# Moving small gate and head steps between the half-blocks of a weight pipeline

## The chip, the cores and the metric

The kernel runs on one core of one Trainium2 chip. The metric is the device time of one execution in microseconds (us), as the median of several runs. Engines: TensorE (PE) multiplies, ScalarE (ACT), VectorE (DVE) and GpSimd (POOL) work on tiles, SyncE (SP) issues most of the loads.

## What is computed

The reference is two model blocks on 256 tokens of width 2048, all in float32. The first block has a pooling mixer, a gated recurrence, cross-attention to a memory and a mixture of 16 experts. The change touches only the second block, which has two layers of this form:

```python
u = rms_norm(x, norm_g)
p = u @ w_in                                  # 2048 x 12304
qk, v, o, z_a, ig, fg, xb, z_b = split(p)
# mLSTM part: 8 heads, chunkwise in the reference
h = mlstm(silu(conv(qk)), v, ig, fg)
h = h * sigmoid(o)                            # then normalised per head
y_a = norm_per_head(h) * head_norm_g * silu(z_a)
# gated linear recurrence
xc = conv(xb) + b
r = sigmoid(xc @ w_a + b_a); i = sigmoid(xc @ w_x + b_x)
log_a = -8 * r * softplus(-lam)
h_b = scan(exp(log_a), xc * i * sqrt(1 - exp(2 * log_a)))
y_b = h_b * silu(z_b)
x = x + concat(y_a, y_b) @ w_out              # 4096 x 2048
```

## The kernel before

**Units and halves.** Every large product is cut in units of 512 output columns. A unit takes all 2048 rows of its weight block as eight halves of 256 rows. SP loads the weights (`raw`), two halves in one DMA. Each operand is split in two float32r parts: ACT copies a half to `w_hi` (line 1220), DVE subtracts to get `w_lo` (line 1716), and PE multiplies three products per tile (`hi*hi`, `hi*lo`, `lo*hi`). `w_hi` and `w_lo` have four slots each, so ACT may be up to four halves ahead of PE: the `w_hi` of half h waits until PE has finished half h-4 (`used`), and PE's half h waits for its `w_lo` (`lo_done`). A unit's result lands in one of two pairs of PSUM banks (`pairs`). Units of `mm_features` have 24 matmuls of 256 columns a half, units of `mm_tokens` 12 of 512.

**Hooks and slots.** All other work is written by hand between the halves. On PE, `hooks={i: f}` of `unit` calls f right behind half i. On ACT and DVE, `work(todo)` runs the functions in `todo[i]` ahead of the engine's own half i. An engine works in program order, so a function that waits for a semaphore at slot i holds up the split of half i and all later ones.

**The stages of a layer.** Units in order: `lru` (8, features), `qk` (4, features), `wb` (4, tokens), `voz` (12, tokens, three for each pair of heads j), `wa` (4, tokens). `m_` counts the first 16.

- `lru_gates(l, j, a)` (line 964, 16 matmul records for each a) multiplies the convolved block with `w_a` and `w_x` behind halves 0 and 2 of unit 2j+2. On ACT in the same unit stand `z_silu(j)`, `sigmoids(j)` (line 1551, eight activations, waits for the second `lru_gates`) and `exps(j)` (lines 1559 and 1561, eight activations). GpSimd multiplies `xc*Ib` (line 1172) once the sigmoids are done, and `Ab*Ab` (line 1174) after `exps`. In the unit behind it follow `one_minus_a2`, `root`, `pad_copy`, `recur`, four `conv_tile` on DVE ahead of halves 4 to 7, `y_hi` and `y_lo`.
- In the `voz` units of pair j: `decay` on PE behind half 0 of the first unit, `decays` on DVE, `weights` on ACT, `weigh` on DVE (line 2254), `numerators`, `head_values`. The finished heads of pair j-1 are gated (`head_gate`), turned by `turn_heads` on PE (line 1036, eight transposes), split by `head_hi` on ACT (line 1672, four activations) and by `head_lo` on DVE (line 2303, four instructions).
- For the last pair, `turn_heads(l, 3)`, `head_hi(3)` and `head_lo(l, 3)` lie in the first `wa` unit. That product reads the heads from `b_hi` and `b_lo`, and its PE half 6 waits for `mh_lo`, which `head_lo` of pair 3 raises:

```python
unit(pc(U[f"wa{l}"] + n), H[f"wa{l}"] + n * HALVES, n % 2, mm_tokens, b_hi, b_lo,
     need={0: (mh_lo, 4 * l + 3), 6: (mh_lo, 4 * l + 4)} if n == 0 else {},
```

Of the kernel before, what the change touches and what calls it, by code (L numbers as in the profile page):

```python
# [91 lines left out]
def program(nc, t, out):  # L92
    with ExitStack() as ctx:
# [311 lines left out]
        for l in (None, 0, 1):  # L405
            for name in (("norm_mix", "norm_xattn", "norm_mem", "norm_ffn", "pool_scale", "lb0", "lb1",
# [4 lines left out]
                n = 64 if "conv" in name and l is not None else \  # L411
# [177 lines left out]
        def _(pe):  # L589
# [88 lines left out]
            for c in range(4):  # L678
# [5 lines left out]
                 hooks={i: (lambda c=i - 4: turn(1, c, xs_first)) for i in range(4, 8)})  # L684
# [117 lines left out]
            for j in range(XHEADS):  # L802
                hooks = {}
# [237 lines left out]
            for l in range(LAYERS):  # L1041
                for c in range(4):
                    turn(4 + l, c, xs_late)
                for n in range(8):
                    hooks = {}
                    if n >= 2 and n % 2 == 0:
                        j = n // 2 - 1
                        hooks = {0: (lambda j=j: lru_gates(l, j, 0)), 2: (lambda j=j: lru_gates(l, j, 1))}
                    unit(pc(U[f"lru{l}"] + n), H[f"lru{l}"] + n * HALVES, n % 2, mm_features, a_hi,
                         a_lo, need=ready(4 + l) if n == 0 else {}, hooks=hooks)  # L1050
                for n in range(4):
                    hooks = {}
                    if n == 0:
                        hooks = {0: lambda: lru_gates(l, 3, 0), 2: lambda: lru_gates(l, 3, 1)}
                    unit(pc(U[f"qk{l}"] + n), H[f"qk{l}"] + n * HALVES, n % 2, mm_features, a_hi,
                         a_lo, hooks=hooks)
                for n in range(4):
                    hooks = {0: {1: lambda: if_gates(l)}, 1: {}, 2: {1: lambda: cols_turn(l)}, 3: {}}[n]
                    unit(pc(U[f"wb{l}"] + n), H[f"wb{l}"] + n * HALVES, n % 2, mm_tokens, b_hi, b_lo,
                         need={0: (lru_lo, 4 * (l + 1))} if n == 0 else {}, hooks=hooks)  # L1060
                for j in range(4):
                    for r in range(3):
                        n = 3 * j + r
                        hooks = {}
                        if r == 0:
                            hooks = {0: lambda: decay(l, j)}
                            if j:
                                hooks[6] = lambda: turn_heads(l, j - 1)
                        if r == 2:
                            hooks = {0: lambda: numerators(l, j)}  # L1070
                        unit(pc(U[f"voz{l}"] + n), H[f"voz{l}"] + n * HALVES, n % 2, mm_tokens, a_hi,
                             a_lo, hooks=hooks)
                for n in range(4):
                    unit(pc(U[f"wa{l}"] + n), H[f"wa{l}"] + n * HALVES, n % 2, mm_tokens, b_hi, b_lo,
                         need={0: (mh_lo, 4 * l + 3), 6: (mh_lo, 4 * l + 4)} if n == 0 else {},
                         hooks={3: lambda: turn_heads(l, 3)} if n == 0 else {})


        @block.gpsimd
# [115 lines left out]
        def _(act):  # L1195
# [324 lines left out]
            def lru_unit(l, m_):  # L1520

                todo = {i: [] for i in range(9)}
                names = [(f"lru{l}", i) for i in range(8)] + [(f"qk{l}", i) for i in range(4)] + \
                        [(f"wb{l}", i) for i in range(4)]

                def pad_copy(i):

                    name, n = (f"lru{l}", 2 * i) if i < 4 else (f"qk{l}", i - 4)
                    u = U[name] + n
                    done(name, n)  # L1530
                    c = 8 * l + i
                    if c:
                        act.wait_ge(conv_ok, c)
                    if i == 0:
                        act.wait_ge(xp_zero, l + 1)
                    read(a.activation(XP[:, :, CONV_W - 1:], bank4(u), ACT.Copy), u)

                def z_silu(j):
                    n = 4 * l + j
                    if n:  # L1540
                        act.wait_ge(lru_lo, n)
                    silu_features(f"lru{l}", 2 * j + 1, Zb)

                def sigmoids(j):
                    n = 4 * l + j
                    act.wait_ge(gates_mm, n + 1)
                    if n:
                        act.wait_ge(lru_lo, n)
                    for dst, b, name in ((Rb, 0, "b_a"), (Ib, 2, "b_x")):
                        for k in range(4):  # L1550
                            m = a.activation(dst[:, k, :],
                                             misc[:, b + k // 2, (k % 2) * S:(k % 2 + 1) * S],
                                             ACT.Sigmoid, bias=col(f"{name}{l}", 4 * j + k))
                    m.then_inc(gates_ok, 1)

                def exps(j):
                    act.wait_ge(gates_ok, 4 * l + j + 1)
                    for k in range(4):
                        a.activation(Ab[:, k, :], Rb[:, k, :], ACT.Exp,
                                     scale=lam_c[:, l, 4 * j + k:4 * j + k + 1])  # L1560
                        m = a.activation(Tb[:, k, :], Rb[:, k, :], ACT.Tanh,
                                         scale=lam_p[:, l, 4 * j + k:4 * j + k + 1])
                    m.then_inc(at_ok, 1)

                def root(j):
                    act.wait_ge(om_ok, 4 * l + j + 1)
                    a.activation(Tb, Tb, ACT.Sqrt).then_inc(sq_ok, 1)

                def y_hi(j):
                    act.wait_ge(y_ok, 4 * l + j + 1)  # L1570
                    a.activation(b_hi[:, 4 * j:4 * j + 4, :], Zb, ACT.Copy).then_inc(lru_hi, 1)

                def qk_silu(n):
                    act.wait_ge(conv_ok, 8 * l + 4 + n + 1)
                    dst = (qm, km)[n // 2]
                    a.activation(dst[:, 4 * (n % 2):4 * (n % 2) + 4, :], xc, ACT.Silu)\
                     .then_inc(qk_ok, 1)

                if m_ <= 7 and m_ % 2 == 1:
                    todo[3].append(lambda: pad_copy(m_ // 2))  # L1580
                if 9 <= m_ <= 12:
                    todo[3].append(lambda: pad_copy(4 + m_ - 9))
                if 2 <= m_ <= 8 and m_ % 2 == 0:
                    j = m_ // 2 - 1
                    todo[3].append(lambda: z_silu(j))
                    todo[6].append(lambda: sigmoids(j))
                    todo[7].append(lambda: exps(j))
                if 3 <= m_ <= 9 and m_ % 2 == 1:
                    j = (m_ - 3) // 2
                    todo[2].append(lambda: root(j))  # L1590
                    todo[7].append(lambda: y_hi(j))
                if 10 <= m_ <= 13:
                    todo[1].append(lambda: qk_silu(m_ - 10))
                return todo
# [8 lines left out]
            for l in range(LAYERS):  # L1603
# [80 lines left out]
                        todo[4].append(rows_2)  # L1684
                    work(todo)
                for j in range(4):
                    todo = {5: [lambda: weights(j)]}
                    if j:
                        todo[3] = [lambda: z_copy(j - 1)]
                    work(todo)  # L1690
                    todo = {3: [lambda: v_copy(j)]}
                    if j:
                        todo[2] = [lambda: head_hi(j - 1)]
                    work(todo)
                    work({3: [lambda: o_copy(j)], 5: [lambda: den_abs(j)]})
                work({3: [lambda: z_copy(3)], 7: [lambda: head_hi(3)]})
                for j in range(3):
# [6 lines left out]
        def _(dve):  # L1704
# [611 lines left out]
            for l in range(LAYERS):  # L2316
                renorm(4 + l, 5 + l, f"norm{l}")
                for m_ in range(16):
# [23 lines left out]
                    if m_ == 14:  # L2342
                        def cols_out():
                            dve.wait_ge(col_t, l + 1)
                            v.tensor_copy(uecol.rearrange("p g t h -> p (g t h)"), misc[:, 2, 0:32])\
                             .then_inc(col_ok, 1)
                        todo[5].append(cols_out)
                    work(todo)
                for j in range(4):
                    todo = {4: [lambda: decays(l, j)], 7: [lambda: weigh(l, j)]}  # L2350
                    if j:
                        todo[1] = [lambda: head_norms(l, j - 1)]
                        todo[4].insert(0, lambda: head_gate(l, j - 1))
                    else:
                        todo[3] = [lambda: add_unit(f"wb{l}", 3)]
                    work(todo)
                    work({3: [lambda: head_lo(l, j - 1)]} if j else {})
                    work({6: [lambda: head_values(l, j)]})
                work({1: [lambda: head_norms(l, 3)], 4: [lambda: head_gate(l, 3)],
                      7: [lambda: head_lo(l, 3)]})  # L2360
# [32 lines left out]
```

## Time and profile before

| | |
|---|---|
| median of 3 runs | 3187.81 us (3185.97 to 3190.95) |
| the profiled execution, its own time | 3185.97 us |
| its span in the trace | 3184.3 us |
| PE busy | 2980.9 us (94%) |
| DVE busy | 1930.0 us (61%) |
| ACT busy | 1633.2 us (51%) |
| POOL busy | 174.3 us (5%) |
| mean granted clock of TensorE | 0.971 of full speed |
| the first layer's gate, qk and wb units | about 1590 to 1998 us of the span |
| its voz units | about 1998 to 2280 us |

A granted clock of 1.00 is 2.4 GHz, 0.50 is 1.2 GHz; a stretch that holds both shows a mean. PE is the engine that is busy nearly all the time; ACT and DVE idle 49% and 39% of the span and run ahead of it as far as the four slots allow.

### The profile page before, as it was taken

To read this page: it belongs to the slowest core of one execution; us is meant where nothing else is said; L and a number is where in the kernel's file an instruction comes from. 1 tells how busy PE (TensorE), PEld (TensorE's weight loads), DVE (VectorE), ACT (ScalarE), POOL (GpSimd) and SP (SyncE) were. 2 spreads that over 40 slices of the span, in tenths; PEclk is the share of its full clock that TensorE was granted. 3 is DMA by queue.
4 is the path that set the end of the run, shared out by engine and by line. 5 is a ranking of instruction groups with operands and counts; after the bars stand their busy time and mean duration, and the time that the engine had idled before them with its cause. 6 is when DMAs were issued, how large, how long until landed. Compare 5 with 4: busy or idle time off the path is not lost.

```text
span 3184.3 us, 41295 instructions
## 1 busy us (share of the span) xinstructions
PE 2980.9 (94%) x16783; PEld 2602.2 (82%) x16783; DVE 1930.0 (61%) x2211; ACT 1633.2 (51%) x1926; POOL 174.3 (5%) x111
## 2 busy tenths in 40 slices
PE   3799999998979999999699999999989999999998
PEld 3798998787767777777599998888869999888886
DVE  3558544433458897879657585555545758555554
ACT  4454444333347676767655544454444555445443
POOL 0403100000000000000001100000000110000000
PEclk8899999999969999999899999999999999999999
DMA  4454656443629898989555455555545545555553
GB/s 149 146 161 145 210 184 241 170 159 120 200 73 355 285 357 282 357 287 357 185 196 173 148 197 177 180 172 183 180 142 180 173 164 186 183 177 174 181 183 134
DMA packets 322887, 629.31 MB, mean 198 GB/s; under 512 B 18425, under 2 KB 28178, under 8 KB 321298
## 3 DMA queue, kind: packets, MB, share of 16 engines
q1 hardware_dynamic: 319776, 617.03, 57.1%
q10 hardware_dynamic: 2642, 8.67, 0.7%
q8 instruction: 133, 2.18, 0.3%
q0 software_dynamic: 288, 1.05, 0.1%
q14 instruction: 48, 0.39, 0.0%
HBM read 619.36 MB, written 7.34 MB: 197 GB/s over the span
## 4 chain that ended last, share of the span: by engine, by line
PE 71%; DVE 10%; ACT 7%; DMA 6%; issue 5%; ACTq 0%; POOL 0%; DVEq 0%; SPq 0%; POOLq 0%
PE pairs L596 14%; PE pairs L598 13%; PE pairs L597 13%; PE pairs L606 8%; PE pairs L608 7%; PE pairs L610 7%; DVE w_lo L1716 5%; ACT w_hi L1220 2%; DMA raw<-in_w_gate_dram 2%; DMA raw<-in_w_up_dram 2%; PE misc L964 2%; DMA raw<-in_w_down_dram 1%; PE misc L864 1%; PE misc L707 1%; PE misc L909 1%
## 5 line engine op out<-in xcount | busy, mean ns | idle before, releaser
L1716 DVE TENSOR_TENSOR w_lo<-raw,w_hi 128x1024 fp32r<-128x1024 f32 x1136 | 1405.6, 1259 | 944.7 <-ACT w_hi L1220 937.7
L1220 ACT ACTIVATE w_hi<-raw 128x1024 fp32r<-128x1024 f32 x1136 | 1178.5, 1057 | 988.9 <-PE pairs L598 584.4
L606 PE MATMUL pairs<-a_hi,w_hi 128*128 128x256 f32 x2176 | 631.9, 290 | 59.8 <-DVE w_lo L1716 59.7
L608 PE MATMUL pairs<-a_lo,w_hi 128*128 128x256 f32 x2176 | 621.8, 286 | 0.0
L610 PE MATMUL pairs<-a_hi,w_lo 128*128 128x256 f32 x2176 | 621.4, 286 | 0.0
L596 PE MATMUL pairs<-w_hi,a_hi 128*128 128x512 f32 x1536 | 608.0, 396 | 8.0 <-DVE w_lo L1716 7.2
L598 PE MATMUL pairs<-w_hi,a_lo 128*128 128x512 f32 x1536 | 598.3, 390 | 0.0
L597 PE MATMUL pairs<-w_lo,a_hi 128*128 128x512 f32 x1536 | 598.2, 389 | 0.0
L606 PEld LDWEIGHTS pairs<-a_hi,w_hi 128*128 128x128 f32 x2176 | 424.0, 195 | 70.0 <-issue 36.4
L596 PE MATMUL pairs<-w_hi,b_hi 128*128 128x512 f32 x1024 | 409.6, 400 | 22.3 <-DVE w_lo L1716 19.1
L608 PEld LDWEIGHTS pairs<-a_lo,w_hi 128*128 128x128 f32 x2176 | 424.4, 195 | 0.5
L610 PEld LDWEIGHTS pairs<-a_hi,w_lo 128*128 128x128 f32 x2176 | 423.7, 195 | 0.0
L598 PE MATMUL pairs<-w_hi,b_lo 128*128 128x512 f32 x1024 | 400.2, 391 | 0.0
L597 PE MATMUL pairs<-w_lo,b_hi 128*128 128x512 f32 x1024 | 400.1, 391 | 0.0
L596 PEld LDWEIGHTS pairs<-w_hi,a_hi 128*128 128x128 f32 x1536 | 288.4, 188 | 79.8 <-DVE w_lo L1716 20.5
L598 PEld LDWEIGHTS pairs<-w_hi,a_lo 128*128 128x128 f32 x1536 | 288.3, 188 | 60.7
L597 PEld LDWEIGHTS pairs<-w_lo,a_hi 128*128 128x128 f32 x1536 | 288.6, 188 | 58.4 <-issue 0.7
L596 PEld LDWEIGHTS pairs<-w_hi,b_hi 128*128 128x128 f32 x1024 | 193.0, 189 | 74.5 <-DVE w_lo L1716 20.8
L597 PEld LDWEIGHTS pairs<-w_lo,b_hi 128*128 128x128 f32 x1024 | 193.3, 189 | 40.9 <-issue 2.9
L598 PEld LDWEIGHTS pairs<-w_hi,b_lo 128*128 128x128 f32 x1024 | 192.9, 188 | 41.1
L661 PE MATMUL misc<-ident,scratch 128*128 128x128 f32 x192 | 40.2, 387 | 62.0 <-DVE scratch L1747 62.0
L2187 DVE SCALAR_TENSOR_TENSOR scratch<-scratch,vecs 128x256 f32<-128x256 f32 x192 | 93.1, 485 | 6.8
(305 smaller groups left out, 2133.4 us busy)
## 6 DMA issues: line engine op xcount, KB each, us to landing
raw<-in_w_in_dram SPq DMA_DIRECT2D x232, 1024.0 KB, 5.1
raw<-in_w_out_dram SPq DMA_DIRECT2D x80, 1024.0 KB, 5.1
raw<-in_w_gate_dram SPq DMA_DIRECT2D x64, 1024.0 KB, 7.2
raw<-in_w_up_dram SPq DMA_DIRECT2D x64, 1024.0 KB, 7.0
raw<-in_w_down_dram SPq DMA_DIRECT2D x64, 1024.0 KB, 6.7
raw<-in_xattn_wk_dram SPq DMA_DIRECT2D x16, 1024.0 KB, 5.2
raw<-in_xattn_wv_dram SPq DMA_DIRECT2D x16, 1024.0 KB, 5.0
raw<-in_xattn_wq_dram SPq DMA_DIRECT2D x16, 1024.0 KB, 5.1
```

Of the source, the lines that this page charges most:

```text
L596: nc.tensor.matmul(o, hi[:, k, tok], w_hi[:, s, q, :], start=k == 0, stop=False)
L597: nc.tensor.matmul(o, hi[:, k, tok], w_lo[:, s, q, :], start=False, stop=False)
L598: m = nc.tensor.matmul(o, lo[:, k, tok], w_hi[:, s, q, :], start=False, stop=last)
L606: nc.tensor.matmul(o, w_hi[:, s, q, fs], hi[:, k, :], start=(k == 0 and f % 2 == 0), stop=False, skip_group_check=True)
L608: nc.tensor.matmul(o, w_hi[:, s, q, fs], lo[:, k, :], start=False, stop=False, skip_group_check=True)
L610: m = nc.tensor.matmul(o, w_lo[:, s, q, fs], hi[:, k, :], start=False, stop=last, skip_group_check=True)
L661: m = nc.tensor.transpose(misc[:, 2 * (n % 2) + k // 2, (k % 2) * S + T * P:(k % 2) * S + (T + 1) * P], src[:, c if N == 3 else n % 2, T, ...
L707: m = nc.tensor.matmul(misc[:, 2 * T + h // 4, (h % 4) * P:(h % 4 + 1) * P], a[:, h, tok], b[:, h, tok], start=True, stop=True)
L964: m = nc.tensor.matmul(misc[:, 2 * m_ + a, f * S:(f + 1) * S], w_ax[:, m_, 2 * a + k, f * P:(f + 1) * P], xc[:, 2 * a + k, :], start=k == ...
L1220: a.activation(w_hi[:, i % HSLOTS], raw[:, i // 2, 2 * (i % 2):2 * (i % 2) + 2, :], ACT.Copy).then_inc(hi_done, 1)
L1716: v.tensor_tensor(w_lo[:, i % HSLOTS], raw[:, i // 2, 2 * (i % 2):2 * (i % 2) + 2, :], w_hi[:, i % HSLOTS].bitcast(F32), ALU.subtract).the ...
L2187: m = v.scalar_tensor_tensor(o, src[:, w:w + S], col(name, 16 * w + n), o, ALU.mult, ALU.add)
```

## The change

It moves work to other slots and hooks; no instruction is added or removed.

```diff
 # PE
-                                hooks[6] = lambda: turn_heads(l, j - 1)
+                                hooks[5] = lambda: turn_heads(l, j - 1)
...
-                         hooks={3: lambda: turn_heads(l, 3)} if n == 0 else {})
+                         hooks={5: lambda: turn_heads(l, 3)} if n == 0 else {})
 # ACT, lru_unit, m_ = 2, 4, 6, 8
-                    todo[6].append(lambda: sigmoids(j))
-                    todo[7].append(lambda: exps(j))
+                    todo[4].append(lambda: sigmoids(j))
+                    todo[6].append(lambda: exps(j))
 # ACT, voz
-                    todo = {5: [lambda: weights(j)]}
+                    todo = {4: [lambda: weights(j)]}
                     if j:
                         todo[3] = [lambda: z_copy(j - 1)]
+                        todo[7] = [lambda: head_hi(j - 1)]
                     work(todo)
-                    todo = {3: [lambda: v_copy(j)]}
-                    if j:
-                        todo[2] = [lambda: head_hi(j - 1)]
-                    work(todo)
+                    work({3: [lambda: v_copy(j)]})
 # DVE, m_ = 14
-                        todo[5].append(cols_out)
+                        todo[4].append(cols_out)
 # DVE, voz
-                    todo = {4: [lambda: decays(l, j)], 7: [lambda: weigh(l, j)]}
+                    todo = {3: [lambda: decays(l, j)], 6: [lambda: weigh(l, j)]}
                     if j:
                         todo[1] = [lambda: head_norms(l, j - 1)]
-                        todo[4].insert(0, lambda: head_gate(l, j - 1))
+                        todo[4] = [lambda: head_gate(l, j - 1)]
+                        todo[7] = [lambda: head_lo(l, j - 1)]
                     else:
-                        todo[3] = [lambda: add_unit(f"wb{l}", 3)]
+                        todo[3].insert(0, lambda: add_unit(f"wb{l}", 3))
                     work(todo)
-                    work({3: [lambda: head_lo(l, j - 1)]} if j else {})
+                    work({})
```

## Rows read from the trace of the kernel before

**Rows 1.** Part 1 of the page: busy time, share, instructions.

```profile
PE 2980.9 (94%) x16783; PEld 2602.2 (82%) x16783; DVE 1930.0 (61%) x2211; ACT 1633.2 (51%) x1926; POOL 174.3 (5%) x111
```

**Rows 2.** Windows of voz: length, PE, PEld, DVE, ACT, POOL busy, clock, DMA, GB/s.

```profile
2070.00:2140.00 70.00, 70.00 (x316) 58.22 (x316) 37.09 (x52) 33.19 (x40) 1.91 (x1) 1.00 0.55 181
```

**Rows 3.** Waits, 1600 to 1995: us in total, times, longest.

```profile
PE pairs L606 <- DVE w_lo L1716: 4.0, 8, 0.8
```

**Rows 4.** Timeline of ACT around a gate unit: start, length, line, operation, idle before.

```profile
1694.16 1.99 ACT L1220 ACTIVATE w_hi<-raw 128x1024 fp32r<-128x1024 f32 x2
...
1707.43 3.03 ACT L1551 ACTIVATE scratch<-misc,vecs 128x256 f32<-128x256 f32 x8 [3.97 <-PE misc L964]
1710.30 1.11 ACT L1220 ACTIVATE w_hi<-raw 128x1024 fp32r<-128x1024 f32 x1
...
1715.94 2.94 ACT L1220 ACTIVATE w_hi<-raw 128x1024 fp32r<-128x1024 f32 x3
```

**Rows 5.** Timelines of DVE and of POOL, same stretch.

```profile
1711.44 2.57 DVE L1716 TENSOR_TENSOR w_lo<-raw,w_hi 128x1024 fp32r<-128x1024 f32 x1 [8.03 <-ACT w_hi L1220]
...
1733.27 1.22 DVE L1716 TENSOR_TENSOR w_lo<-raw,w_hi 128x1024 fp32r<-128x1024 f32 x1
...
1710.54 2.40 POOL L1172 TENSOR_TENSOR scratch<-scratch 128x1024 f32<-128x1024 f32 x1 [33.78 <-ACT scratch L1551]
```

**Rows 6.** Timeline of PE, same stretch.

```profile
1707.04 0.47 PE L606 MATMUL pairs<-a_hi,w_hi 128*128 128x256 f32 x1
...
1719.14 0.39 PE L606 MATMUL pairs<-a_hi,w_hi 128*128 128x256 f32 x1 [0.24 <-DVE w_lo L1716]
...
1734.55 0.38 PE L606 MATMUL pairs<-a_hi,w_hi 128*128 128x256 f32 x1 [0.75 <-DVE w_lo L1716]
```

**Rows 7.** The chain of waits, same stretch: start, length, work.

```profile
1717.01 2.08 DVE w_lo L1716
...
1749.62 0.43 PE misc L964 x2
```

**Rows 8.** Timeline of ACT: features, then tokens.

```profile
2397.08 1.06 ACT L1220 ACTIVATE w_hi<-raw 128x1024 fp32r<-128x1024 f32 x1 [2.09 <-PE pairs L610]
...
2408.60 1.06 ACT L1220 ACTIVATE w_hi<-raw 128x1024 fp32r<-128x1024 f32 x1 [1.76 <-PE pairs L610]
...
2151.15 1.06 ACT L1220 ACTIVATE w_hi<-raw 128x1024 fp32r<-128x1024 f32 x1 [1.60 <-PE pairs L598]
...
2156.59 1.06 ACT L1220 ACTIVATE w_hi<-raw 128x1024 fp32r<-128x1024 f32 x1 [1.60 <-PE pairs L598]
```

**Rows 9.** Timelines of PE, ACT and DVE in the first wa unit.

```profile
2291.95 0.48 PE L596 MATMUL pairs<-w_hi,b_hi 128*128 128x512 f32 x1
...
2292.23 1.57 ACT L1672 ACTIVATE b_hi<-misc,vecs 128x256 fp32r<-128x256 f32 x4 [2.48 <-PE misc L1036]
...
2293.84 1.66 DVE L2303 SCALAR_TENSOR_TENSOR b_lo<-misc,vecs,b_hi 128x256 fp32r<-128x256 f32 x4 [2.82 <-ACT b_hi L1672]
2295.41 1.21 DVE L1716 TENSOR_TENSOR w_lo<-raw,w_hi 128x1024 fp32r<-128x1024 f32 x1
```

**Rows 10.** Timeline of DVE in a first voz unit.

```profile
2150.72 1.01 DVE L2254 SCALAR_TENSOR_TENSOR scratch<-misc,scratch 128x384 f32<-128x384 f32 x2
```

**Rows 11.** Timeline of PE: first matmuls after three gaps.

```profile
753.07 0.38 PE L606 MATMUL pairs<-a_hi,w_hi 128*128 128x256 f32 x1 [2.11 <-DVE w_lo L1716]
...
772.60 0.47 PE L596 MATMUL pairs<-w_hi,b_hi 128*128 128x512 f32 x1 [3.60 <-DVE w_lo L1716]
...
2388.37 0.55 PE L606 MATMUL pairs<-a_hi,w_hi 128*128 128x256 f32 x1 [4.58 <-DVE w_lo L1716]
```

**Rows 12.** Windows around these gaps: length, PE busy, clock, DMA, GB/s.

```profile
750.00:760.00 10.00, 7.89 (x63) 1.00 0.32 106
...
770.00:780.00 10.00, 7.40 (x26) 0.83 0.31 105
...
2390.00:2400.00 10.00, 10.00 (x69) 0.78 0.92 316
```

## The prediction, made before the run

> **What bounds the kernel now.** First the busy times: PE is busy for 94% of the span, DVE for 61%, ACT for 51% [rows 1]. So a slot costs something only where PE then waits. The windows by stage say where it waits now: in `voz` not at all, 70.00 us busy of 70.00 at the full clock [rows 2]. The waits of the gate stage say the same of it but for one thing: PE waits for `w_lo` eight times a layer, 4.0 us in total as the records end [rows 3]. These are two places for each of the four j; the PE timeline shows them, a gap of 0.24 us and one of 0.75 us [rows 6]. Last the timelines of ACT and DVE around one gate unit, to see which work has how much cover [rows 4, 5].
>
> The unit of cover is a half. Four halves of features take 2408.60 - 2397.08 = 11.52 us, so one takes 2.88; two halves of tokens take 2156.59 - 2151.15 = 5.44, so one takes 2.72 [rows 8]. With four slots, PE has at most three halves ready when ACT stops at a slot.
>
> **Part 1: sigmoids 6 to 4, exps 7 to 6 (eight times in all).** The second `lru_gates` is done when PE resumes with half 3 at 1707.04; the sigmoids start at 1707.43, having waited 3.97 us [rows 4, 6]. So they can't start sooner in an earlier slot: their input isn't there. What changes is what lies ahead of the wait. Before, ACT had already made `w_hi` of halves 3, 4 and 5, and PE had 3 x 2.88 = 8.6 us of work. Now only half 3 is ready, 2.88 us. On the chain to half 4 lie the sigmoids, `w_hi`, `w_lo`. Before, the same chain led to half 6: `w_hi` started at 1710.30, its `w_lo` took 2.57 us from 1711.44, against 1.21 us elsewhere, while GpSimd ran its 2.40 us product, which the sigmoids release [rows 4, 5, 9]. That product starts at the same point now, so I keep the 2.57: `w_lo` of half 4 is ready at 1714.01 and PE starts half 4 at 1714.06. Half 3 ends at 1707.04 + 2.88 = 1709.9, plus some 0.2 for its slow first matmul, 1710.1. PE waits 4.0 us.
>
> Then: before, from the first `w_hi` behind the sigmoids (1710.30) to the first behind the exps (1715.94) [rows 4]. Now two `w_hi` stand there, one more at 2.94 / 3 = 0.98, so `w_hi` of half 6 starts at 1716.9 and, with the 2.08 us of its `w_lo` [rows 7], half 6 is ready at 1720.05. PE would be there at 1714.06 + 5.76 = 1719.82 and waits 0.28 more. Half 7 starts at 1722.98, against 1719.14 [rows 6]: 3.84 us late.
>
> Some is given back in the next unit. There PE waited 0.75 us at its half 4 (1734.55), and somewhat more at 5 to 7, where the four `conv_tile` make DVE the slower engine. `w_lo` of half 7 was ready at 1719.09 [rows 7], that of this half 4 at 1733.27 + 1.22 = 1734.49 [rows 5]. The work between is unchanged; now it begins when half 7 is ready, 1720.05 + 1.21 = 1721.26, so it ends at 1736.66. PE gets there at 1722.98 + 5 x 2.88 = 1737.38 and finds it ready. The next `lru_gates` starts nine halves after that unit's start: 1725.86 + 25.92 = 1751.8, against 1749.62 [rows 7]. Net 2.2 us for each j, 8 x 2.2 = 17.6.
>
> **Part 2: what a 4 us gap does to the clock.** This is the price that I can only bound. After a gap of 2.11 us the clock stayed at 1.00 in that 10 us window. The one with a gap of 3.60 us has a mean clock of 0.83, which is 3.4 us at the half level. After the gap of 4.58 us it stood at 0.78 over 2390 to 2400, thus low until 2394.4, 6.0 us past the resumption at 2388.37 [rows 11, 12]. Work at half the clock loses half the low time, so one fall costs 0 (none), 1.7 or 3.0 us. A 4.0 us gap is nearest to the 3.60 one; I take 2.1 us, between 1.7 and 3.0 and nearer the first. It also covers the 0.28 wait at half 6, so 1.8 net: 8 x 1.8 = 14.4.
>
> The Trainium skill (TensorE: Matmul & The Clock Gate, section "HAM oscillation — how this bites in real kernels") speaks against this change: a wait repeated every tile makes the array throttle again every time, and the loss is half of the throttled time. The trace agrees for the 3.60 gap, 0.83 in its window. By it the eight gaps cost 14.4 as above; by the row of the 2.11 gap alone they would cost nothing.
>
> **Part 3: heads in voz (pairs 1 to 3 of both layers, six times).** All the times of one passage can be read in the first `wa` unit, where the same three steps follow each other [rows 9]. PE resumes at 2291.95 behind the transposes; `head_hi` starts at 2292.23, `head_lo` runs 2293.84 to 2295.50, the `w_lo` behind it 2295.41 to 2296.62. Now in voz `head_hi` and `head_lo` stand ahead of half 7, and the transposes behind half 5. PE has half 6 ready only: 2291.95 + 2.72 = 2294.67, and half 7 is ready at 2296.65. PE waits 2.0 us. Before, `head_hi` and `head_lo` had a whole unit of slack and cost nothing, so nothing comes back: 6 x 2.0 = 12.0. I put no clock fall here, as 2.0 lies at the gap that held.
>
> **Part 4: last pair (twice).** The transposes go from behind half 3 to behind half 5, while PE's half 6 needs `mh_lo`. Two halves, 5.44 us, covered the passage; now none does. From PE's resumption (2291.95) to the end of `head_lo` (2295.50) are 3.6 us [rows 9]: 2 x 3.6 = 7.2. The gap, like 3.60, should cost a clock fall too, 2 x 2.1 = 4.2.
>
> **Parts at nothing.** `decays` 4 to 3, `weights` 5 to 4, `weigh` 7 to 6: `weigh` starts at 2150.72 and takes 1.01 us [rows 10], half 5 there ends about 5 us later, and it gets earlier; without that cover `turn_heads` would wait. `decays` at slot 3 still has halves 1 and 2 of PE ahead of it, 5.4 us for some 2.4 of `decays` and one `w_lo`. `cols_out` waits for PE's half 1, with two halves ready behind it. `head_gate` gets later by one slot, still two halves ahead of the transposes. Each would cost its wait beyond 5.4 us. No DMA changes; the weight loads wait for `w_lo` of the halves that come later, by 4 us at most, with most of a unit (23 us) to land.
>
> **Sum.** 17.6 + 14.4 + 12.0 + 7.2 + 4.2 = 55.4 us. The profiled execution took 3185.97 us (span 3184.3), the lowest of three; it gives 3241.4, and the median of 3187.81 gives 3243.2. I forecast 3243.
>
> **Rivals.**
> - *Same waits, but the clock holds* (4.0 us is less than the gap that drops it here, as with 2.11): 17.6 + 12.0 + 7.2 = 36.8, with 3188: 3225. For it: only one gap between 3 and 4.5 us stands before full-clock work. Chance 0.14.
> - *The clock falls longer and also in voz*: 8 x (3.0 - 0.3) + 2 x 3.0 + 6 x 1.7 = 37.8 on top of 36.8: 3262. For it: the 6.0 us at 2388; against it: 2.11 held. Chance 0.10.
> - *The voz part is hidden* because ACT runs `w_hi` of half 7 before `head_hi`; program order forbids it. 3231. Chance 0.04.
> - *Faster*: the exps come out ahead of one more half and lift the present waits while no new one forms. The present pair of units holds 1749.62 - 1707.04 = 42.6 us for 14 halves, 40.3, so 2.1 to 2.3 us are to be had, 8 x 2.1 = 17: 3171. It decides at the cover: the passage sigmoids, `w_hi`, `w_lo` (7.0 us) would have to fit in 2.9. Chance 0.03.
> - *No change that counts*: the slots move but PE finds its halves ready, 3188. It would need gates ready two halves before the wait ends; the 3.97 us wait speaks against it. Chance 0.03.
>
> **The numbers.** The forecast, all four waits with most clock falls, has 0.66. Its own range is 3234 to 3253: falls at 5 of 10 gaps to 10 of 10 with the larger price for half. The whole range, 3223 to 3262, takes in the held clock. A measurement of this kernel tells 0.2% (6.4 us) from no change. Faster 0.03, same 0.03, slower 0.94.
>
> **What the profile after would show.** A PE gap of about 4 us at line 606 behind `w_lo`, eight times; the 0.75 us gaps gone; a `w_lo` of about 2.6 us just ahead; the granted clock under 1.00 in the gate units; gaps at line 596 of about 1.8 us (record to record) six times and of about 3.4 us twice, the latter released by `b_lo`. I am wrong if the gaps in gate units are under 3 us (then the 2.57 or the order at slot 4 was misread), if the clock stays at 1.00, or if PE stays 100% busy in voz.

## The result

The changed kernel takes 3242.24 us (median of 4 runs, 3237.13 to 3243.43) against 3187.41 us for the kernel before (4 runs, 3185.97 to 3190.95). The ratio is 1.0168, with a 95% interval of 1.0149 to 1.0185: 1.7% slower. The forecast was 3243.

Part 1 of the page after, then the windows of the stretch that [rows 2] shows before:

```profile
PE 2997.2 (92%) x16783; PEld 2617.2 (81%) x16783; DVE 1927.7 (59%) x2211; ACT 1630.9 (50%) x1926; POOL 174.0 (5%) x111
```

```profile
2070.00:2140.00 70.00, 68.26 (x306) 1.00 0.50 166
```

The counts of instructions are those of [rows 1]. DVE and ACT are as busy as before to 2.3 us, PE is busy 16 us longer, and the span is 58 us longer (3242.3 against 3184.3). So PE's work got slower in places and waits were added. Voz, without a wait before, now has 1.74 us of it in this window.

The waits of PE in the first layer's gate stage, which answer to [rows 3], and the first matmul behind one of each kind of gap (gate unit, voz, first wa unit), from the timeline of PE:

```profile
PE pairs L606 <- DVE w_lo L1714: 15.1, 4, 3.8
```

```profile
1722.04 0.58 PE L606 MATMUL pairs<-a_hi,w_hi 128*128 128x256 f32 x1 [3.77 <-DVE w_lo L1714]
...
2110.35 0.50 PE L596 MATMUL pairs<-w_hi,a_hi 128*128 128x512 f32 x1 [1.74 <-DVE w_lo L1714]
...
2327.00 0.80 PE L596 MATMUL pairs<-w_hi,b_hi 128*128 128x512 f32 x1 [3.35 <-DVE b_lo L2301]
```

Eight small waits of this stage (0.24 and 0.75 us) have become four of 3.77 us, and the 0.75 us ones are gone. In the whole trace sixteen gaps are new: eight of 3.77 us, six of 1.74 and two of 3.35, at the sixteen places of the prediction. `w_lo` is now line 1714 and `b_lo` line 2301.

ACT, DVE and GpSimd around the second gate unit, to be read beside [rows 4, 5]:

```profile
1715.44 3.03 ACT L1551 ACTIVATE scratch<-misc,vecs 128x256 f32<-128x256 f32 x8 [10.92 <-PE misc L964]
1718.32 2.05 ACT L1220 ACTIVATE w_hi<-raw 128x1024 fp32r<-128x1024 f32 x2
...
1724.88 2.94 ACT L1220 ACTIVATE w_hi<-raw 128x1024 fp32r<-128x1024 f32 x3
```

```profile
1719.45 3.67 DVE L1714 TENSOR_TENSOR w_lo<-raw,w_hi 128x1024 fp32r<-128x1024 f32 x2 [14.97 <-ACT w_hi L1220]
1725.96 4.34 DVE L1714 TENSOR_TENSOR w_lo<-raw,w_hi 128x1024 fp32r<-128x1024 f32 x3 [2.84 <-ACT w_hi L1220]
```

```profile
1718.55 2.35 POOL L1172 TENSOR_TENSOR scratch<-scratch 128x1024 f32<-128x1024 f32 x1 [34.81 <-ACT scratch L1551]
```

ACT now waits 10.92 us for the gates in place of 3.97, with nothing made meanwhile, and DVE behind it waits 14.97 us in place of 8.03. Two `w_hi` follow the sigmoids, then the exps, then the next `w_hi` at 1724.88, 6.56 us behind the first (before 5.64).

The clock, by windows of 14 us around the ten gaps over 3 us (eight of gate units, then the two of wa units; PE alone):

```profile
1660.00:1674.00 14.00, 10.35 (x74) 0.88 0.72 240
1718.00:1732.00 14.00, 10.23 (x75) 0.88 0.72 232
1776.00:1790.00 14.00, 10.23 (x64) 0.76 0.69 233
1836.00:1850.00 14.00, 10.23 (x73) 0.88 0.34 104
...
2487.00:2501.00 14.00, 10.23 (x66) 0.76 0.70 232
2547.00:2561.00 14.00, 10.80 (x77) 0.88 0.73 239
2605.00:2619.00 14.00, 10.34 (x73) 0.88 0.70 235
2663.00:2677.00 14.00, 10.23 (x74) 0.88 0.31 96
...
2323.00:2337.00 14.00, 10.64 (x39) 0.76 0.44 151
3150.00:3164.00 14.00, 10.64 (x44) 0.88 0.44 152
```

In all ten places the clock fell to the half level. A mean of 0.88 over 14 us is 3.4 us at that level, a mean of 0.76 is 6.7 us. Work then loses half of this time, but for the part that lies in the gap, where there is no work. By windows of 1 us that is 1.4 to 3.0 us a fall: 15.6 us for the eight and 4.5 for the two.

### The profile page after: what moved, and what is told of

It is laid out like the page before. It is cut to its first block, busy times and chain, and to the rows that moved or that the text cites. A ratio compares the mean times of both kernels' runs of the same rounds, so it can differ in the third digit from the quotient of the medians.

```text
span 3242.3 us, 41295 instructions
## 1 busy us (share of the span) xinstructions
PE 2997.2 (92%) x16783; PEld 2617.2 (81%) x16783; DVE 1927.7 (59%) x2211; ACT 1630.9 (50%) x1926; POOL 174.0 (5%) x111
## 3 DMA queue, kind: packets, MB, share of 16 engines
q0 software_dynamic: 288, 1.05, 0.1%
## 4 chain that ended last, share of the span: by engine, by line
PE 75%; DVE 9%; DMA 6%; ACT 5%; issue 5%; ACTq 0%; POOL 0%; DVEq 0%; SPq 0%; POOLq 0%
PE pairs L596 13%; PE pairs L598 13%; PE pairs L597 13%; PE pairs L606 9%; PE pairs L608 9%; PE pairs L610 9%; DVE w_lo L1714 5%; DMA raw<-in_w_gate_dram 3%; ACT w_hi L1220 2%; PE misc L964 2%; DMA raw<-in_w_up_dram 2%; DMA raw<-in_w_down_dram 1%; PE misc L864 1%; PE misc L707 1%; PE misc L909 1%
## 5 line engine op out<-in xcount | busy, mean ns | idle before, releaser
L610 PE MATMUL pairs<-a_hi,w_lo 128*128 128x256 f32 x2176 | 628.0, 289 | 0.0
L606 PEld LDWEIGHTS pairs<-a_hi,w_hi 128*128 128x128 f32 x2176 | 431.5, 198 | 88.7 <-DVE w_lo L1714 51.9
L608 PEld LDWEIGHTS pairs<-a_lo,w_hi 128*128 128x128 f32 x2176 | 431.4, 198 | 0.5
L610 PEld LDWEIGHTS pairs<-a_hi,w_lo 128*128 128x128 f32 x2176 | 430.5, 198 | 0.0
```

What stands on the lines that cost most here:

```text
L606: nc.tensor.matmul(o, w_hi[:, s, q, fs], hi[:, k, :], start=(k == 0 and f % 2 == 0), stop=False, skip_group_check=True)
L608: nc.tensor.matmul(o, w_hi[:, s, q, fs], lo[:, k, :], start=False, stop=False, skip_group_check=True)
L610: m = nc.tensor.matmul(o, w_lo[:, s, q, fs], hi[:, k, :], start=False, stop=last, skip_group_check=True)
```

## The experiments

Every run below was compared with the kernel before on its own chip; the medians of before were 3188 to 3190 us there. One number beside the median is used: the span less the start of the first `lru_gates` matmul (line 964). What lies ahead of that is the same code in all kernels, and took 1639.7 us in the trace of before and up to 1647.3 in others. The two rows it rests on, of before and of after:

```profile
L964 PE MATMUL misc<-scratch x256: 377/379/379, 1639.7 to 2617.1; 128*128 128x256 f32 x128
```

```profile
L964 PE MATMUL misc<-scratch x256: 377/379/379, 1644.2 to 2660.1; 128*128 128x256 f32 x128
```

Behind that point the kernel before takes 3184.3 - 1639.7 = 1544.6 us and the changed one 3242.3 - 1644.2 = 1598.1: 53.5 us more. This is called the tail below.

### The gate part alone

```diff
-                    todo[6].append(lambda: sigmoids(j))
-                    todo[7].append(lambda: exps(j))
+                    todo[4].append(lambda: sigmoids(j))
+                    todo[6].append(lambda: exps(j))
```

> The gate part alone (sigmoids at slot 4, exps at slot 6). The theory of the prediction: eight waits of PE of about 3.8 us between records, eight clock falls, and some of it given back in the unit behind; 17.6 + 14.4 = 32 us over the kernel before, 3219 to 3221. Rival, clock of no weight: only 17.6 over, 3205. Rival, the gate part harmless and the loss elsewhere: 3188.

Measured: 3220.84 us, ratio 1.0101 (1.0084 to 1.0118); tail 31.0 us longer. The waits of PE in the first layer's gate stage, and one of the gaps:

```profile
PE pairs L606 <- DVE w_lo L1716: 15.1, 4, 3.8
```

```profile
1723.31 0.38 PE L606 MATMUL pairs<-a_hi,w_hi 128*128 128x256 f32 x1 [3.77 <-DVE w_lo L1716]
```

There are eight such gaps in the two layers, and at each the clock fell, for 6.8 us twice and for 3.4 us six times. The gate part makes more than half of the loss, as the sum had it.

### The heads of pairs 1 to 3 alone

```diff
-                                hooks[6] = lambda: turn_heads(l, j - 1)
+                                hooks[5] = lambda: turn_heads(l, j - 1)
...
+                        todo[7] = [lambda: head_hi(j - 1)]
...
-                        todo[2] = [lambda: head_hi(j - 1)]
...
+                        todo[7].append(lambda: head_lo(l, j - 1))
...
-                    work({3: [lambda: head_lo(l, j - 1)]} if j else {})
+                    work({})
```

> Transposes behind half 5, head_hi and head_lo ahead of half 7 for pairs 1 to 3, all else as in the kernel before. The prediction: six waits of 2.0 us and no clock fall, 3199.5 (plus 12.0). Rival, these gaps also throttle: plus 22, 3210. Rival, hidden: 3188.

Measured: 3201.46 us, ratio 1.0041 (1.0027 to 1.0055); tail 11.3 us longer. Six gaps of 1.73 us. Windows of 10 us around the three of the first layer:

```profile
2090.00:2100.00 10.00, 8.26 (x37) 6.46 (x37) 6.46 (x9) 7.39 (x11) 0.00 (x0) 1.00 0.41 143
2163.00:2173.00 10.00, 8.26 (x40) 6.53 (x39) 6.20 (x8) 7.21 (x11) 0.00 (x0) 1.00 0.38 126
2237.00:2247.00 10.00, 8.27 (x37) 6.50 (x36) 6.54 (x9) 7.39 (x11) 0.00 (x0) 1.00 0.42 146
```

PE idles 1.74 us in each and the clock (the 1.00) holds; it does so at the three gaps of the second layer too. The waits alone make the 11.3 us, and the rival that these gaps throttle falls.

### The last pair alone

```diff
-                         hooks={3: lambda: turn_heads(l, 3)} if n == 0 else {})
+                         hooks={5: lambda: turn_heads(l, 3)} if n == 0 else {})
```

> Transposes of the last pair behind half 5 alone. The prediction: two waits of 3.6 us with a clock fall each, 7.2 + 4.2 = 11.4 over, 3199. Rival, no clock fall: 7.2 over, 3194.6. Rival, hidden: 3188.

Measured: 3202.13 us, ratio 1.0042 (1.0025 to 1.0059); tail 8.7 us longer in the profiled execution. Both gaps are 3.36 us, but their clocks differ. The first matmul behind each gap, then the windows:

```profile
2308.21 0.50 PE L596 MATMUL pairs<-w_hi,b_hi 128*128 128x512 f32 x1 [3.36 <-DVE b_lo L2303]
...
3112.31 0.80 PE L596 MATMUL pairs<-w_hi,b_hi 128*128 128x512 f32 x1 [3.36 <-DVE b_lo L2303]
```

```profile
2305.00:2315.00 10.00, 6.79 (x30) 5.62 (x31) 7.29 (x9) 6.37 (x9) 0.00 (x0) 1.00 0.44 148
3109.00:3119.00 10.00, 6.69 (x23) 5.48 (x24) 6.13 (x8) 5.46 (x8) 0.00 (x0) 0.83 0.43 141
```

The same gap behind the same work left the clock alone once and dropped it once. So the wait's length doesn't decide the fall by itself. 7.2 us of waits, as predicted, and one fall of 1.5 us (3.4 us at the half level, 0.3 of them in the gap) account for the 8.7. The median's 13.8 us over before is larger than the tail. This trace's first part was also the longest of the set but one (1646.9 us), so I read the price from the tail, and the interval of the ratio (8 to 19 us) holds both. All four executions lie within 1.7 us of each other; why median and tail differ by 5 us is left open.

### The parts costed at nothing

```diff
-                    todo = {5: [lambda: weights(j)]}
+                    todo = {4: [lambda: weights(j)]}
...
-                        todo[5].append(cols_out)
+                        todo[4].append(cols_out)
...
-                    todo = {4: [lambda: decays(l, j)], 7: [lambda: weigh(l, j)]}
+                    todo = {3: [lambda: decays(l, j)], 6: [lambda: weigh(l, j)]}
...
-                        todo[4].insert(0, lambda: head_gate(l, j - 1))
+                        todo[4] = [lambda: head_gate(l, j - 1)]
...
```

> Only the parts costed at nothing: decays at 3, weights at 4, weigh at 6, cols_out at 4, head_gate behind decays. The prediction: the same time within 0.2%, 3187.5, and PE busy all through voz. Rival: decays ahead of the split of half 3 makes PE wait at half 3 in each of eight places, 1 us or more each, 3196 or above.

Measured: 3187.46 us, ratio 0.9994 (0.9984 to 1.0003); tail 0.8 us shorter. PE is busy all of the same voz window as [rows 2]:

```profile
2070.00:2140.00 70.00, 70.00 (x315) 57.83 (x314) 37.40 (x52) 33.62 (x39) 1.91 (x1) 1.00 0.53 175
```

These parts cost nothing, as predicted. The four tails add up to 31.0 + 11.3 + 8.7 - 0.8 = 50.2 of the 53.5 us. Of the 3.3 us that are left, the clock in the two `wa` units explains 3.0: it cost 4.5 us in the changed kernel and 1.5 in the run of the last pair alone.

### Filling the gap, to price the clock

```diff
+            def keep_busy(u, r, count):
+                copied(pe, u - 1)
+                for _ in range(count):
+                    nc.tensor.matmul(pairs[:, 1 - r, 0, 0:S], a_hi[:, 0, 0:P], a_hi[:, 0, :],
+                                     start=True, stop=True)
...
+                                 3: (lambda n=n: keep_busy(U[f"lru{l}"] + n, 0, 30))}
...
```

(on top of the gate part; the last gate unit of a layer, the first `qk` unit, gets the same hook)

> The gate part alone, with 30 matmuls of a_hi by a_hi (256 columns each, 0.12 us, 3.6 us in all) put on PE behind half 3, where it would wait. Their result is never read; nothing else is changed. They fill the gap, so the clock shouldn't fall. Theory: the wait itself costs 17.6 us and the clock the rest, so 3205 to 3208 and a granted clock of 1.00 in the gate units. Rival, the clock has no part in the loss: as the gate part alone, 3221, or above.

Measured: 3208.93 us, ratio 1.0056 (1.0039 to 1.0073); tail 18.8 us longer, against 31.0 for the gate part alone. The window around the first such place, and the first matmul of half 4 there:

```profile
1659.00:1669.00 10.00, 9.78 (x82) 9.57 (x81) 5.00 (x3) 9.97 (x18) 4.30 (x2) 1.00 0.85 294
```

```profile
1663.85 0.39 PE L606 MATMUL pairs<-a_hi,w_hi 128*128 128x256 f32 x1 [0.22 <-DVE w_lo L1724]
```

PE is busy 9.78 of 10 us and the clock stays at 1.00, though half 4 starts no sooner: at 1663.85, against 1663.66 in the gate part alone. PE still waits 0.22 us for `w_lo` behind the filling, so the filling doesn't hold it up. Counted from the start of half 3, half 4 starts 7.04 us later (1656.81 to 1663.85), against 6.98 in the gate part alone (1656.68 to 1663.66); that is at most 0.5 us for the eight places. So the waits cost 18.3 to 18.8 us, where 17.6 was predicted, and the clock the rest of 31.0, 12.2 to 12.7 us, where 14.4 was predicted. Useless work on PE made the kernel 12 us faster.

The Trainium skill (TensorE: Matmul & The Clock Gate, section "What's actually happening") says that throttled is the default state and that activity releases it. This run agrees: with the gap filled the window shows 1.00, and at the unfilled gaps of the changed kernel the windows above show 0.76 to 0.88.

### Holding GpSimd back

```diff
                     pool.wait_ge(gates_ok, n + 1)
+                    pool.wait_ge(at_ok, n + 1)
                     g.tensor_tensor(Ib, xc, Ib, ALU.mult).then_inc(ui_ok, 1)
-                    pool.wait_ge(at_ok, n + 1)
```

(on top of the gate part)

> The gate part alone, with GpSimd's product of xc and Ib held back until the exps are done, so it no longer runs beside the w_lo of half 4. Theory: that w_lo takes 1.2 us in place of 2.57, the gap at half 4 falls to about 2.4 us, another of about 2 us opens at half 6, whose w_lo is now the slow one, and the clock falls in few of them or none: about 3210. Rival, w_lo's 2.57 us has another cause: gap at half 4 still 3.8 us and 3221 or above.

Measured: 3224.54 us, ratio 1.0107 (1.009 to 1.0124); tail 34.1 us longer. The timeline of DVE, then of GpSimd, in the second gate unit:

```profile
1719.97 2.36 DVE L1716 TENSOR_TENSOR w_lo<-raw,w_hi 128x1024 fp32r<-128x1024 f32 x2 [14.97 <-ACT w_hi L1220]
1726.47 6.62 DVE L1716 TENSOR_TENSOR w_lo<-raw,w_hi 128x1024 fp32r<-128x1024 f32 x3 [4.14 <-ACT w_hi L1220]
```

```profile
1725.63 2.41 POOL L1173 TENSOR_TENSOR scratch<-scratch 128x1024 f32<-128x1024 f32 x1 [40.34 <-ACT scratch L1561]
1728.00 2.88 POOL L1174 TENSOR_TENSOR scratch<-scratch 128x1024 f32<-128x1024 f32 x1
```

The cause of the 2.57 us is shown: with GpSimd still, two `w_lo` take 2.36 us, and beside its two products three take 6.62. The Trainium skill (GPSIMD Engine Reference, section "1. Specifications") states that GpSimd shares its SBUF interfaces with VectorE, with contention for DVE instructions that have two SBUF inputs. `w_lo` is one, and the trace agrees: 1.18 us each without GpSimd's products, 2.2 beside them.

The gap at half 4 fell to 2.46 us, as expected, but my time was 14 us too low. The other gaps in and behind this unit, from the timeline of PE:

```profile
1729.17 0.39 PE L606 MATMUL pairs<-a_hi,w_hi 128*128 128x256 f32 x1 [0.47 <-DVE w_lo L1716]
...
1747.42 0.38 PE L606 MATMUL pairs<-a_hi,w_hi 128*128 128x256 f32 x1 [0.72 <-DVE w_lo L1716]
```

What I missed is mostly the chain of DVE behind. Its three `w_lo` end at 1726.47 + 6.62 = 1733.09, 11.85 us behind the start of half 4 (1721.24); in the changed kernel they end 8.26 us behind it (1725.96 + 4.34 - 1722.04). So the 0.7 us gap in the unit behind, which the gate part alone had removed, is back in six of eight places. The clock fell in each of the eight gate units, but a fall at half 4 mostly took the place of waits: where it fell there, PE came later to half 6 and waited some 0.5 us, and where it held, PE waited 1.91. From one gate unit's half 4 to the next one's are 59.25 us in the first case (1721.24 to 1780.49) and 59.31 in the second (1780.49 to 1839.80), against 54.88 in the kernel before; 4.4 us more, eight times, are the whole loss. In the third gate unit, the timeline of PE and the windows:

```profile
1780.49 0.39 PE L606 MATMUL pairs<-a_hi,w_hi 128*128 128x256 f32 x1 [2.46 <-DVE w_lo L1716]
...
1788.41 0.38 PE L606 MATMUL pairs<-a_hi,w_hi 128*128 128x256 f32 x1 [1.91 <-DVE w_lo L1716]
```

```profile
1776.00:1786.00 10.00, 7.54 (x63) 7.34 (x63) 2.64 (x3) 9.97 (x20) 1.12 (x1) 1.00 0.91 312
1786.00:1796.00 10.00, 8.09 (x56) 7.89 (x55) 9.06 (x6) 5.87 (x7) 4.11 (x2) 0.83 0.35 112
```

Here the clock held at the 2.46 us gap and fell right behind the 1.91 us gap, 8 us later; whether that gap alone would have dropped it, the trace doesn't tell. In the other three gate units of that layer the clock fell at the 2.46 us gap. The second layer shows the same, but there the second gate unit is the one that held at first: in all six falls at gaps of 2.46 us and two behind gaps of 1.91. "Few or none" was wrong.

### One slot of cover less instead of two

```diff
-                    todo[6].append(lambda: sigmoids(j))
+                    todo[5].append(lambda: sigmoids(j))
```

> The kernel before with only the sigmoids moved, from slot 6 to 5; exps stay at 7. One half less of cover in place of two. Theory: PE waits 1.1 us at half 5 and the clock holds; w_lo of half 7 and all behind it comes 1.0 us later, 8 x 1.0 = 8 over the kernel before, 3196. Rival, cover of two halves is enough: 3188. Rival, each wait also throttles: 3209.

Measured: 3198.22 us, ratio 1.0027 (1.0017 to 1.0037); tail 7.3 us longer. The gap is 0.95 us, and the 0.75 us gap behind it stays:

```profile
1719.95 0.39 PE L606 MATMUL pairs<-a_hi,w_hi 128*128 128x256 f32 x1 [0.95 <-DVE w_lo L1716]
```

The time is 8 us longer, as worked out from the cover of two halves, and no clock fall shows in the gate units (the granted clock is 1.00 over 1600 to 1960 us).

### Later instead of sooner

The opposite direction, three kernels on top of the kernel before.

```diff
-                    todo[7].append(lambda: exps(j))
+                    todo[8].append(lambda: exps(j))
```

> The kernel before with only the exps moved, one slot later (7 to 8), behind w_hi of half 7. Theory: the 2.1 us that PE loses in each pair of units come from the exps ahead of half 7's w_hi and from the DVE work that then starts about 1 us late; with the exps behind it the gap of 0.24 us goes and that of 0.75 us shrinks or goes: 8 x 1.2 to 8 x 2.1, thus 3171 to 3178. Rival, the gap in the unit behind is set by GpSimd and the convolution alone: only 8 x 0.4 = 3 less, 3185.

Measured: 3186.9 us, ratio 0.9992 (0.9983 to 1.0002). The 0.24 us gap went, the other grew from 0.75 to 1.05 us:

```profile
1736.03 0.39 PE L606 MATMUL pairs<-a_hi,w_hi 128*128 128x256 f32 x1 [1.05 <-DVE w_lo L1716]
```

My theory fell, the rival held: the gap in the unit behind hangs on the chain behind the exps. Its first step on DVE (line 2197) starts 12.51 us behind the sigmoids' start, against 12.71 before, so it gains only 0.2 us, while PE arrives sooner and waits longer.

```diff
-                            todo[4 + f].append(lambda f=f: conv_tile(l, i, f))
+                            todo[5 + f].append(lambda f=f: conv_tile(l, i, f))
```

> The kernel before with only the four conv_tile of each unit one slot later (5 to 8 in place of 4 to 7). Theory: the gap of 0.75 us at half 4 comes from the first conv_tile, which stands ahead of that half's w_lo; it goes, but the fourth conv_tile and y_lo now both stand ahead of w_lo of the next unit's half 0, where DVE arrives at most 1 us late: 8 x 1.0 less at best, 3180 to 3184. Rival: the wait only moves to the next unit, 3188.

Measured: 3185.31 us, ratio 0.9989 (0.998 to 0.9998). The gap moved to the next unit's half 0:

```profile
1753.29 0.36 PE L606 MATMUL pairs<-a_hi,w_hi 128*128 128x256 f32 x1 [0.78 <-DVE w_lo L1716]
```

So the gap moved on, as the rival had it, though the tail is 3.6 us shorter (3188.3 - 1647.3 = 1541.0). Both moves together, and `y_lo` out of the crowded unit:

```diff
...
-                        todo[8].append(lambda: y_lo(l, j))
+                    if 4 <= m_ <= 10 and m_ % 2 == 0:
+                        todo[1].append(lambda: y_lo(l, (m_ - 4) // 2))
```

> The kernel before with three moves to later slots: exps 7 to 8, conv_tile to 5 to 8, y_lo to slot 1 of the next unit, where DVE has little to do. Theory: no wait of PE is left in the gate units, 8 x 2.1 = 17 less, 3171 to 3174. Rival: y_lo late holds back z_silu and the next gates, and PE waits there, 3185 or above.

Measured: 3176.93 us, ratio 0.9959 (0.9946 to 0.9973); tail 14.8 us shorter, a little less than the 17 us expected. PE has no wait left in these units:

```profile
1700.00:1750.00 50.00, 50.00 (x397) 1.00 0.54 184
1750.00:1800.00 50.00, 50.00 (x394) 1.00 0.51 170
```

This version beats both kernels, the one before by 13 us and the changed one by 65.

## Why the prediction was right, and where it was off

- **Gate waits** (17.6 us): shown. The gaps have the place predicted and about the length (3.77 us record to record), and the run with filled gaps puts their net cost at 18.3 to 18.8 us. The run with the sigmoids one slot later than here (slot 5) loses the 8 us that the same working gives. The 0.28 us wait at half 6 doesn't show where the clock fell, as said.
- **What comes back**: shown. The gap of 0.75 us is gone in the changed kernel.
- **`w_lo` at 2.57 us beside GpSimd**: shown. The two `w_lo` take 3.67 us here and 2.36 with GpSimd held back.
- **Clock falls in gate units** (14.4 us): the mechanism was right and the size near. The clock fell at eight of eight gaps. The filled gaps price this at 12.2 to 12.7 us, the windows of this profile at 15.6 us, of which the small waits that a fall covers come off.
- **Voz** (12.0 us): shown, tail 11.3 us, no fall.
- **Last pair** (7.2 + 4.2 us): the waits were right. The falls were taken as certain and are not: two of two in the changed kernel (4.5 us), one of two in the run of this part alone (1.5 us).
- **Parts at nothing**: shown, -0.8 us.
- **A step that missed.** The argument took a fall to follow from the nearest gap length: 3.60 us falls, 2.11 us holds. The clock fell at gaps of 2.46 us six times of eight and behind gaps of 1.91 us twice (in the run with GpSimd held back), and held once at 3.36 us. The forecast was saved by gate gaps of 3.77 us, where 16 of 16 fell, eight here and eight in the gate part alone. What decides in the middle is left open; no run varied it by itself.
- **A price that rested on a wrong reading.** The upper price of a fall, 3.0 us, was taken from the low clock behind the 4.58 us gap. The window ahead shows that the clock was low for 9.2 of 10 us, thus for 3 us and more before that gap began (2388.37 - 4.58 = 2383.79):

```profile
2380.00:2390.00 10.00, 4.16 (x21) 0.54 0.00 0
```

So that row doesn't price a gap in full work. The runs give 1.5 to 1.6 us a gate fall, net, where 1.8 was taken; that a long fall costs up to 3.0 us here, too, wasn't to be read from it.

- **How near the total came.** 3243 against 3242.24 is closer than the terms are. The waits of the gate part were 0.7 to 1.2 us too low, its clock about 2 us too high and voz 0.7 too high; that these errors partly cancel is luck.

## What to carry to other kernels

When a helper engine runs in program order, what stands ahead of a waiting instruction is its cover: moving the instruction to an earlier slot doesn't start it sooner if its input sets the time, it only strips the halves that were made meanwhile. Count the cover in the bound engine's time against the chain from the wait's end to the next operand, and take that chain's lengths where a neighbour engine is running too. Price a new gap on TensorE with its clock, and where a gap can't be removed, see who else starts late behind it: a wait that is lifted at one slot often stands again at the next.

## What was not expected

The clock's answer to a gap isn't a matter of its length alone: behind the same instructions it held at one gap of 3.36 us and fell at the other, and it fell at six of eight gaps of 2.46 us. And 240 matmuls whose result nobody reads, 30 in each of eight gaps, took the gate part's kernel from 3220.84 to 3208.93 us.
